# A hybrid decoder step on one core: a round of the top-256 selection after every second pair of index heads instead of after each

### Which function is being tuned?

```python
def indexer_scores(qi, wi, ki):
    dots = jnp.einsum('bqhd,bsd->bqhs', qi, ki).astype(jnp.float32)
    return jnp.einsum('bqh,bqhs->bqs', wi.astype(jnp.float32) * IDX_SCALE, jax.nn.relu(dots))

def block_fn(args):                       # 128 queries of the prompt
    qa_b, qi_b, wi_b, start = args
    qpos = start + jnp.arange(BLOCK_Q)
    sc = indexer_scores(qi_b, wi_b, ki)
    sc = jnp.where((key_pos[None, :] <= qpos[:, None])[None], sc, -jnp.inf)
    _, sel = lax.top_k(sc, topk)          # topk = 256
    ...
```

### What was edited?

The rounds of the group (7, 6) that stand between the weighings p = 8 to 23 follow only the odd ones of them. Eight rounds (0 to 7) instead of sixteen (0 to 15) are interleaved, and the loop behind starts with round 8 instead of round 16. The number of rounds, and every other instruction, stays.

```diff
                 for p in range(EARLY, len(PAIRS)):
                     weigh(p)
-                    best((7, 6), p - EARLY)
-                for rnd in range(len(PAIRS) - EARLY, ROUNDS):
+                    if (p - EARLY) % 2:
+                        best((7, 6), (p - EARLY) // 2)
+                for rnd in range((len(PAIRS) - EARLY) // 2, ROUNDS):
                     best((7, 6), rnd)
                 for rnd in range(ROUNDS):
                     best((5, 4), rnd)
```

### What did one profiled run look like?

The page is one execution under the profiler, slowest core; times in us unless marked ns, Lnnn a source line. Parts: engine busy times, 40 slices in busy tenths (PEclk is TensorE's granted clock), DMA queues, the critical chain, the costliest instruction groups (busy, mean ns, idle before and its releaser), DMA issues. The chain is left out here.

```text
span 2104.8 us, 35874 instructions
## 1 busy us (share of the span) xinstructions
PE 1971.4 (94%) x13917; PEld 1810.8 (86%) x13917; DVE 1283.0 (61%) x2450; ACT 709.1 (34%) x1444; POOL 684.7 (33%) x776
## 2 busy tenths in 40 slices
PE   6999899999999897997799989899999999999997
PEld 6878798999997795554499987899999999999997
DVE  5049999999880354443365244687676676643535
ACT  5233222111212473444322245643232232332423
POOL 5786657577990132553200210300000100301000
PEclk9999999999999998999799999899999999999999
DMA  5022132245764723210384112134545532635334
GB/s 177 22 86 77 64 94 81 88 140 169 266 201 142 252 79 112 61 41 6 110 238 132 31 42 70 32 123 140 186 147 166 166 116 87 218 97 176 120 91 138
DMA packets 205309, 251.59 MB, mean 120 GB/s; under 512 B 29092, under 2 KB 185924, under 8 KB 204628
## 3 DMA queue, kind: packets, MB, share of 16 engines
q1 hardware_dynamic: 171684, 167.77, 26.5%
q0 software_dynamic: 9360, 54.37, 7.3%
q10 hardware_dynamic: 24096, 27.15, 3.6%
HBM read 202.56 MB, written 74.00 MB: 131 GB/s over the span
## 5 line engine op out<-in xcount | busy, mean ns | idle before, releaser
L960 PE MATMUL pz<-w_hi,n_hi 128*128 128x384 f32 (+2 forms) x720 | 246.0, 342 | 0.7 <-POOL w_lo L714 0.3
L960 PE MATMUL pz<-w_hi,n_lo 128*128 128x384 f32 (+2 forms) x720 | 239.9, 333 | 0.0
L960 PE MATMUL pz<-w_lo,n_hi 128*128 128x384 f32 (+2 forms) x720 | 239.9, 333 | 0.0
L867 DVE MATCH_REPLACE8 sel<-m,sel 128x1024 f32<-128x1024 f32 (+4 forms) x224 | 205.5, 922 | 0.0
L864 DVE MAX8 m<-sel 128x8 f32<-128x1024 f32 (+4 forms) x224 | 197.7, 926 | 0.2
L3713 PE MATMUL p_c<-n_t_hi,blk 128*128 128x264 f32 x1120 | 192.3, 286 | 1.8 <-DVE blk L3430 1.8
L3713 PEld LDWEIGHTS p_c<-n_t_hi,blk 128*128 128x128 f32 x1120 | 159.9, 189 | 2.0 <-issue 2.0
L960 PEld LDWEIGHTS pz<-w_hi,n_hi 128*128 128x128 f32 x720 | 138.3, 192 | 16.9 <-issue 14.3
L3713 PE MATMUL p_c<-mix_hi,blk 128*128 128x264 f32 x816 | 141.3, 285 | 0.0
L960 PEld LDWEIGHTS pz<-w_hi,n_lo 128*128 128x128 f32 x720 | 138.4, 192 | 0.0
L960 PEld LDWEIGHTS pz<-w_lo,n_hi 128*128 128x128 f32 x720 | 138.3, 192 | 0.0
(11 more groups left out here) (497 smaller groups left out, 5176.1 us busy)
## 6 DMA issues: line engine op xcount, KB each, us to landing
w_raw<-in_w_in SPq DMA_DIRECT2D x26, 768.0 KB, 4.7
blk_raw<-in_w_ffn_in SPq DMA_DIRECT2D x72, 256.0 KB, 3.1
relu<-z_qb SPq DMA_DIRECT2D x24, 512.0 KB, 4.7
blk_raw<-in_w_ffn_out SPq DMA_DIRECT2D x58, 192.0 KB, 2.5
z_b<-z ACTq DMA_DIRECT2D x48, 192.0 KB, 1.9
gates<-z ACTq DMA_DIRECT2D x48, 176.0 KB, 2.9
gate<-gates SPq DMA_DIRECT2D x24, 352.0 KB, 3.6
out_new_win_sample<-in_cache_win_kv POOLq DMA_DIRECT2D x8, 1016.0 KB, 5.7
```

The source lines that it names most:

```text
L867: dve.match_replace(out=sel[0:r, o:o + n], in_to_replace=m8[0:r, u, :], in_values=sel[0:r, o:o + n], imm_value=PICKED).then_inc(s_rep, 1)
L960: m = pe.matmul(out, tokens(a, k, i), b[:, n % 2, k, 0:w], start=(k == 0 and p == 0), stop=(k == KC - 1 and p == 2))
```

### How long did it take before?

| what | value |
|---|---|
| median of three runs | 2106.84 us (2102.32 to 2113.15) |
| span of the profiled execution, first to last instruction | 2104.8 us |
| PE (matmul) busy | 1971.4 us, 94% |
| DVE (VectorE) busy | 1283.0 us, 61% |
| ACT (ScalarE) busy | 709.1 us, 34% |
| POOL (GpSimd) busy | 684.7 us, 33% |
| DMA | 251.59 MB, mean 120 GB/s |

### What was expected?

VectorE was taken to bound the kernel, its unit 0 date gating TensorE at group 11. Lateness 12.6, less 3.4 at the mask, plus 1.8 us of clock gave 11.0 on 2106.84: 2117.8 us, own range 2114 to 2121, overall 2106 to 2125.

### What happened to the run time?

The edit cost 0.68% of the run time.

The changed kernel takes 2122.39 us (median of 6 runs, 2118.52 to 2127.77), the kernel before, run beside it, 2108.95 us (6 runs, 2102.32 to 2115.68). The ratio is 1.0068, 95% interval 1.0047 to 1.0088: 0.7% slower, or +14.3 us with 9.9 to 18.6 (by the medians alone +13.4). The forecast was +11.0 us. The profiled execution took 2123.13 us with a span of 2121.3 us, 16.5 us above the span before.

A forecast was written before the change was run, and what follows sets the result against it.

The forecast's parts named there:

- the 9.2 us of date: VectorE's reduction of unit 0: 9.2 us later than before, from 12.6 later at the mask less 3.4 regained.
- TensorE in the weighings: Pairs up to 23: waits for ScalarE's clips go, pair 23's dots start at 247.04 us, TensorE about 10.3 us ahead.
- VectorE's idle time: Among the weighings: VectorE now idles for 12 to 13 us, and no work goes in exchange.
- VectorE's date at the mask of (7, 6): After the rounds of (7, 6): eight more rounds, 35.0 us, less weighings ending 22.4 us earlier, put VectorE 12.6 us later.
- the rival: End of the weighings: a last weighing held for a low half of 3.5 us puts VectorE 16 us later.
- The mask itself: Mask of (7, 6): without a low half beside it 1.7 us instead of 5.34, of which 3.4 us were taken back.
- The chain behind: Unit 0, SyncE's load, GpSimd's unit 3 and low half (11, 1), TensorE's group 11: all 9.2 us later.
- The cold start: TensorE behind the pause of 21.5 us at group 11: low granted clock, charged 1.8 us, between 1.4 and 3.5.
- From the turn to the end: Logits turned near 644 to 645 us; the shift goes through with nearly no slack, phases behind cost nothing otherwise.
- Lead kept: Rival, 0.07: low half (11, 1) isn't held by unit 0, whose date is by 493.3 us; 2096.5 us, faster.
- Absorbed: Rival, 0.28: part of VectorE's lateness is lost where TensorE and the DMAs wait anyway; 2111 to 2113 us.
- Later still: Rival, 0.15: mask meets a low half again, cold start lasts longer, last weighing is held; 2123 to 2126 us.

The follow-up runs named there:

- twelve: Kernel before with twelve rounds of (7, 6) between the weighings, none after pairs 17, 19, 21 and 23: 2109.05 us, ratio 1.0003 to the kernel before.
- half_first: Changed kernel with GpSimd's low half (11, 1) ahead of units 2 and 3 instead of behind them: 2120.81 us, ratio 1.0048 to the kernel before.
- after_warm7: Changed kernel with seven gate steps of overwritten matmuls in TensorE's pause ahead of group 11: 2122.33 us, ratio 1.0064 to the kernel before.
- late14: Kernel before with twelve unused MAX8 searches added on VectorE ahead of the third group: 2126.15 us, ratio 1.0082 to the kernel before.
- after_warm: Changed kernel with six gate steps of overwritten matmuls in TensorE's pause ahead of group 11: 2126.10 us, ratio 1.0088 to the kernel before.

### Why the prediction came out as it did

The direction, the chain and its place were as forecast. The measured 2122.4 us lies 4.6 us above the forecast, inside the wide range of 2106 to 2125 us but outside the forecast's own, 2114 to 2121 us. The sum 12.6 - 3.4 + 1.8 = 11.0 had terms of the wrong size: the 9.2 us of date, 12.6 - 3.4, were 14.4 us, and the 1.8 us of clock can't be seen.

**TensorE in the weighings: right in size, its reason incomplete.** Its waits for clips went, pair 23's dots started at 246.66 us (forecast 247.04), and it reached group 11 10.7 us sooner (10.3). The prediction put the waits down to the round behind each pair alone. But the longest of them, the 4.37 us of pair 23, stands behind a weighting that took 3.59 us beside a low half, as two rows of before show. An earlier low half of before lay beside a round instead, and the searches in it were not longer than others:

```profile
251.62 3.59 DVE L849 SCALAR_TENSOR_TENSOR sel<-relu,wi_s,sel 128x384 f32<-128x384 f32 x1
251.25 3.53 POOL L714 TENSOR_TENSOR w_lo<-w_raw,w_hi 128x1536 fp32r<-128x1536 f32 x1
...
232.32 2.21 DVE L864 MAX8 m<-sel 128x8 f32<-128x1024 f32 x2
233.22 3.49 POOL L714 TENSOR_TENSOR w_lo<-w_raw,w_hi 128x1536 fp32r<-128x1536 f32 x1
```

**VectorE's idle time: nearly right.** 11.8 us more than before, forecast as 12 to 13 us in exchange for nothing. The run twelve supports that this is the cause: no added idle time, no loss. But the forecast took idle time and lateness at the mask for one thing, 12.6 us. The lateness was 16.3 us: the 11.8 us of idle time, and 4.5 us by which the same work took longer.

**VectorE's date at the mask of (7, 6): the term that failed.** I put the end of pair 23 at 250.5 us, 0.5 us of it for one meeting with a low half. It was 254.20 us, so the mask came 16.3 us later, not 12.6. The profile shows two meetings that the forecast hadn't placed: the causal mask at 230.14 us took 3.46 us, beside the low half of 229.51 us, and the two weightings at 245.76 us took 4.66 us (the first of them alone 3.37) instead of about 1.3 (1.33 for two), beside that of 245.24 us. The first hardly counts: without it VectorE would have waited for pair 20's clip, which ended at 237.55 us, 0.46 us ahead of the weighting of 238.01 us. The second pushes the last pair: 250.89 us, behind a weighting and not behind a clip, though both clips of pair 23 were done at 248.50 us. The last pair and its mask then took 2.26 and 0.98 us, where before they took 1.33 and 0.29 us. I had written that a low half of (5, 1) falls there, and costed it at 0.5; a held weighing with 3.5 us stood only in the rival.

**The mask itself: right in kind.** Its meeting with a low half went: 5.34 to 1.23 us, -4.1 (forecast -3.4). My estimate of 1.7 us for it without a neighbour was too high: its 1920 columns took 1.23 us, no more than the 1408 of the earlier trace rows.

**The way from the mask to unit 0: one meeting not foreseen.** The addition of the sample columns at L892 met unit 0's product on GpSimd, 2.42 us; before, the same operation (L891) took 0.17 us. That is +2.25. The sum by these rows is 16.3 - 4.1 + 2.25 = 14.4 us, which is the whole of 515.98 - 501.60. I had 9.2.

The Trainium skill (SBUF — State Buffer, SBUF: two separate sides) says that VectorE and GpSimd share a pair of ports as an exclusive lock, taken for a whole instruction by whichever starts first, and that VectorE needs it in a two-port mode, or with two inputs in SBUF while GpSimd reads SBUF. The rows above agree for the causal mask, the weighting and L892, all with two inputs, which end 0.05 to 0.4 us behind GpSimd's instruction. MAX8 reads one array, and its pair takes 2.21 us beside the low half of 233.22 us above, as in the earlier trace rows.

**The chain behind: right, but not complete.** Group 11 started 14.1 us later, 0.1 us behind the low half. What I had put among the things that merely "move with it", the weights of group 12 behind SyncE's late loads, is a second way, nearly as long (half_first). It changes no number of the forecast, but it does decide what a repair must reach.

**The cold start: not seen in the time.** It was there in the trace, 4 us at the lower clock, and the kernel without it (after_warm7) is not measurably faster, so no run here shows the term of 1.8 us or rules it out. Why nothing of it shows stays open: the gate steps behind have waits of their own for ScalarE, 3.8 us in after and 7.1 us in after_warm7, and a single profile of the same kernel moves the turn by 4 us. The pause also doesn't change the clock in this stage for good, since 532 us on has 0.98.

**From the turn to the end.** The profile gives +18.8 us at the turn and +19.6 at the phase end against the first profile of before, and +14.4 and +15.3 against the second; the first had a short gate stage. Forecast was 644 to 645 us, measured 652.4. The phases behind take 1404.2 us in after, and 1407.2 and 1398.7 us in the two profiles of before, so they show no part of the change.

**The rivals.** "Lead kept" was wrong for this change, and its deciding point of 493.3 us has the 2.0 us with the wrong sign. With the chain's length, unit 0 at 493.3 us would start group 11 at 505.9 us, 8.3 us ahead of before's 514.22 and not 10.3; for no pause at all it has to be 501.60 - 2.0 - 10.3 = 489.3 us. The runs fit that: at 489.9 us the pause is gone and the lead brings 8 to 9 us; at 502.3 us (twelve) there is a pause of 8.9 us. "Absorbed" has the rows against it: group 11 started 14.1 us later on a unit 0 that was 14.4 us later, and TensorE's waits for value loads sum to 5.2 us in after, 4.8 before. The times say the same less sharply, as 16.5 us of date cost 17.3 in late14, with 10.8 to 23.8 by the interval. "Later still" had the held last weighing right, with +16 at the mask, and the rest of it wrong: the mask didn't meet a low half, and the cold start isn't seen.

### What carries over to other kernels?

Ask of a work-ahead that is thinned out not only which engine it frees but what the engine that did it does in exchange: here VectorE got 11.8 us of idle time, and its date, two groups of rounds later, was the one that gated TensorE. A lead is worth only what it meets; it was thrown away at group 11, and worth 8 to 9 us once the units stood six rounds earlier, so the two edits belong together. When an instruction is late, follow every in-order queue that its signal passes, since half_first removed one way and found another behind it, nearly as long.

### What did the runs show of the hardware?

- One `TENSOR_TENSOR` of 32x32 on VectorE takes 0.17 us alone and 2.42 us beside a GpSimd product that has 2.37 us to go. The loss goes with what is left of GpSimd's instruction: 2.25 us with 2.37 us left here, and 3.17 us with 3.31 us left for the 128x128 mask (0.29 us before, 3.46 us in after). So an instruction that is nothing in the table of groups can cost 2 to 3 us by its date.
- TensorE's granted clock had fallen to 0.50 by 506 us, in a pause that began at 501.5 us, and it was still 0.50 in 528 to 532 us, the first 4 us of work; in 532 to 536 us it was 0.98.
- A change that moves a date by 14 us moves the phase end in a single profile by 15.3 or 19.6 us, by which execution it is compared with. From group 11 to the turn it is 119.4 us in one profile of before and 125.0 in the other, 124.1 in after and 119.5 in after_warm, with the same instructions in that stretch.
